# A convolution tap and the rests of f moved to GpSimd, small passes joined on the array, and the down projection in two halves

### Which function is being tuned?

```python
h = rmsnorm(x, pre_mix_norm)
z = h @ w_in + b_in
aq, ak, av, mq, mk, mv, mo, mi, mf, gates = jnp.split(z, SPLIT_POINTS, axis=-1)
ya = windowed_gqa_attention(aq, ak, av, attn_sink)          # heads reshaped
ym = bidirectional_mlstm(mq, mk, mv, mo, mi, mf, mlstm_norm)
merged = sigmoid(g_att) * (ya @ w_att_branch) + sigmoid(g_mlstm) * (ym @ w_mlstm_branch)
x = x + rmsnorm(merged @ w_out, post_mix_norm)
h2 = rmsnorm(x, pre_ffn_norm)
a, gate = jnp.split(h2 @ w_ffn_up, 2, axis=-1)              # 2 x 2816 channels
a = centred_depthwise_conv(a, ffn_conv_w, ffn_conv_b)       # three taps along the rows
f = jax.nn.gelu(a, approximate=True) * gate
x = x + rmsnorm(f @ w_ffn_down, post_ffn_norm)
```

### What does the change do?

- VectorE keeps the first tap. GpSimd multiplies the third tap into a buffer, adds it to `conv`, and computes the rest of f (`fl`). The gate product follows two tiles behind instead of one, the parts of f three instead of two.
- The down projection takes output tiles 0 to 3 first, two f per weight unit, and then tiles 4 to 7 each over all f. The sums of the first four are read one unit apart. The weights are packed in that order on the host.
- The squares of the 8 output tiles are added on VectorE, so that TensorE sums two tiles instead of eight; the same for pairs of tiles in the mLSTM heads.
- The 2 extra rows of the attention values are computed in four column groups of the array and then added by one product with `pick`. The 8 + 8 rows that are spread over all partitions are taken by four row groups of the array at a time, and ScalarE reads them in four passes instead of six.

```diff
 def down_tiles(n):
 
-    return [divmod(j, FT) for j in range(KT * n, KT * (n + 1))]
+    if n < FT // 2:
+        return [(d, f) for f in (2 * n, 2 * n + 1) for d in range(KT // 2)]
+    return [(KT // 2 + j // FT, j % FT) for j in range(KT * (n - FT // 2), KT * (n - FT // 2 + 1))]
 
 
 def last_down(d):
 
-    return (FT * (d + 1) - 1) // KT
+    return FT // 2 - 1 if d < KT // 2 else FT // 2 + (FT * (d + 1 - KT // 2) - 1) // KT
+
+
+def sum_at(d):
+
+    return last_down(d) + (d if d < KT // 2 else 0)
...
+            pool.wait_ge(dve_done, V.at("hw", KT - 1))
+            did(nc.gpsimd.memset(mmc[:], 0.0), "mmc0")
...
+            def f_rest(f):
+                pool.wait_ge(act_done, A.at("fh", f))
+                did(nc.gpsimd.tensor_tensor(fp[:, f, 1], fw[:, f % 4], fp[:, f, 0].bitcast(F32), ALU.subtract), "fl", f)
+
+            for f in range(FT):
+                pool.wait_ge(dve_done, V.at("asum", f))
+                did(nc.gpsimd.tensor_scalar(tmp[:, f % 2, 0:NY], af[:, f % 4, 2:2 + NY], col(C_CW + 2 * FT + f), None, ALU.mult),
+                    "tap2", f)
+                pool.wait_ge(dve_done, V.at("tap0", f))
+                pool.wait_ge(pool_done, G.at("tap2", f))
+                did(nc.gpsimd.tensor_tensor(cv[:, f % 4], cv[:, f % 4], tmp[:, f % 2, 0:NY], ALU.add), "taps", f)
+                if f >= 3:
+                    f_rest(f - 3)
+            for f in range(FT - 3, FT):
+                f_rest(f)
...
             def spread():
-                for b in range(6):
-                    act.wait_ge(pe_done, T.at("spread", b))
-                    r0 = 3 * (b % 3)
-                    m = min(3, 2 * HEADS - r0)
-                    src = ps[:, 2 + b, 0:m * NT].rearrange("p (r t) -> p r t", r=m)
-                    if b < 3:
-                        did(nc.scalar.activation(nm[:, r0:r0 + m], src, ACT.Copy, scale=-1.0), "nm", b)
-                    else:
-                        did(nc.scalar.activation(en[:, r0:r0 + m], src, ACT.Exp, scale=-1.0), "en", b)
+                by_half = [x[:].rearrange("p (d h) t -> p d h t", d=2) for x in (nm, en)]
+                most = [ps[:, 2 + 2 * w:4 + 2 * w, 0:(HEADS - 1) * NT].rearrange("p d (h t) -> p d h t", t=NT) for w in range(2)]
+                act.wait_ge(pe_done, T.at("spread", 1))
+                did(nc.scalar.activation(by_half[0][:, :, 0:HEADS - 1], most[0], ACT.Copy, scale=-1.0), "nm", 0)
+                did(nc.scalar.activation(by_half[1][:, :, 0:HEADS - 1], most[1], ACT.Exp, scale=-1.0), "en", 0)
+                act.wait_ge(pe_done, T.at("spread", 2))
+                did(nc.scalar.activation(by_half[0][:, :, HEADS - 1], ps[:, 6:8, 0:NT], ACT.Copy, scale=-1.0), "nm", 1)
+                did(nc.scalar.activation(by_half[1][:, :, HEADS - 1], ps[:, 6:8, NT:2 * NT], ACT.Exp, scale=-1.0), "en", 1)
...
             def gelu(f):
-                act.wait_ge(dve_done, V.at("taps", f))
+                act.wait_ge(pool_done, G.at("taps", f))
...
+                if f >= 3:
+                    f_parts(f - 3)
...
+                if c == CH_M:
+                    dve.wait_ge(pe_done, T.at("va_parts"))
...
+            def head_sum(h):
+                dve.wait_ge(act_done, A.at("squ", h))
+                did(TT(sqo[:, ET * h], sqo[:, ET * h], sqo[:, ET * h + 1], ALU.add), "hsum", h)
...
-            def taps(f):
-                cf, a = cv[:, f % 4], af[:, f % 4]
+            def tap(f):
                 dve.wait_ge(act_done, A.at("middle", f))
-                did(STT(cf, a[:, 0:NY], col(C_CW + f), cf, ALU.mult, ALU.add), "tap0", f)
...
-            def f_rest(f):
-                dve.wait_ge(act_done, A.at("fh", f))
-                did(TT(fp[:, f, 1], fw[:, f % 4], fp[:, f, 0].bitcast(F32), ALU.subtract), "fl", f)
-
             for f in range(FT):
                 a_sum(f)
                 rest_after(2 * f)
-                taps(f)
+                tap(f)
                 gate_sum(f)
                 rest_after(2 * f + 1)
-                if f >= 1:
-                    gated(f - 1)
                 if f >= 2:
-                    f_rest(f - 2)
+                    gated(f - 2)
+            gated(FT - 2)
             gated(FT - 1)
...
+            def square_sum(d):
+                dve.wait_ge(act_done, A.at("sqf", d))
+                if d > 1:
+                    dve.wait_ge(dve_done, V.at("fsum", d - 1))
+                did(TT(sqo[:, 0, 0:NY], sqo[:, 0, 0:NY], sqo[:, d, 0:NY], ALU.add), "fsum", d)
+
             for n in range(FT):
                 for d in range(KT):
-                    if last_down(d) == n:
+                    if sum_at(d) == n:
                         out_sum(d)
+                    if 0 < d < KT - 1 and sum_at(d) + 1 == n:
+                        square_sum(d)
...
+                if c == CH_M:
+                    for k in range(KT):
+                        j = k % 4
+                        i = nc.tensor.matmul(ps[32 * j:32 * j + 32, 2 + c % 2, 0:GROUPS * HD], xw[:, k, a:a + 32], wv[k // 4][:, k % 4],
+                                             start=k < 4, stop=k >= 4, skip_group_check=True, tile_position=(0, 32 * j))
+                    did(i, "va_parts")
+                    continue
                 for k in range(KT):
-                    i = mm(ps[0:m, 2 + c % 2, 0:GROUPS * HD], xw[:, k, a:a + m], wv[k // 4][:, k % 4], k == 0, k == KT - 1)
+                    i = mm(ps[:, 2 + c % 2, 0:GROUPS * HD], xw[:, k, a:a + m], wv[k // 4][:, k % 4], k == 0, k == KT - 1)
                 did(i, "va", c)
+                if c == CH_M + 1:
+                    pe.wait_ge(dve_done, V.at("va_parts"))
+                    did(mm(ps[0:2, 7, 0:GROUPS * HD], pick[:, 0:2], pt[:, 0, 0:GROUPS * HD], True, True), "va", CH_M)
...
             def spread():
                 pe.wait_ge(act_done, A.at("sel"))
-                for b in range(6):
-                    r0 = 3 * (b % 3)
-                    for r in range(r0, min(r0 + 3, 2 * HEADS)):
-                        row = ROWS * (b // 3) + 32 * (r // HEADS) + r % HEADS
-                        i = mm(ps[:, 2 + b, (r - r0) * NT:(r - r0 + 1) * NT],
-                               ident[0:2 * ROWS, row:row + 1].to_broadcast([2 * ROWS, P]), sel[:], True, True)
-                    did(i, "spread", b)
+
+                def row(j, h, bank, c):
+                    q = slice(32 * j, 32 * j + 32)
+                    return nc.tensor.matmul(ps[:, bank, c * NT:(c + 1) * NT], ident[q, 32 * j + h:32 * j + h + 1].to_broadcast([32, P]),
+                                            sel[q], start=True, stop=True, skip_group_check=True, tile_position=(32 * j, 0))
+
+                last = HEADS - 1
+                for j in range(2):
+                    i = row(j, last, 6 + j, 0)
+                did(i, "spread", 0)
+                for h in range(last):
+                    for j in range(4):
+                        i = row(j, h, 2 + j, h)
+                did(i, "spread", 1)
+                pe.wait_ge(pe_done, T.at("spread", 0))
+                for j in range(2, 4):
+                    i = row(j, last, 4 + j, 1)
+                did(i, "spread", 2)
...
             def head_squares(h):
-                pe.wait_ge(act_done, A.at("squ", h))
-                for e in range(ET):
-                    i = mm(ps[:, 2 + h, 0:NT], ones[:], sqo[:, ET * h + e], e == 0, e == ET - 1)
-                did(i, "ss_head", h)
+                pe.wait_ge(dve_done, V.at("hsum", h))
+                did(mm(ps[:, 2 + h, 0:NT], ones[:], sqo[:, ET * h], True, True), "ss_head", h)
...
-            def out_squares(d):
-                pe.wait_ge(act_done, A.at("sqf", d))
-                return mm(ps[:, down_bank(0), 0:NY], ones[:], sqo[:, d, 0:NY], d == 0, d == KT - 1)
...
-                        pe.wait_ge(dve_done, V.at("fl", f))
+                        pe.wait_ge(pool_done, G.at("fl", f))
...
-                for d in range(KT - 1):
-                    if last_down(d) + 2 == n:
-                        out_squares(d)
-            did(out_squares(KT - 1), "ss_out")
...
+            pe.wait_ge(dve_done, V.at("fsum", KT - 2))
+            mm(ps[:, down_bank(0), 0:NY], ones[:], sqo[:, 0, 0:NY], True, False)
+            pe.wait_ge(act_done, A.at("sqf", KT - 1))
+            did(mm(ps[:, down_bank(0), 0:NY], ones[:], sqo[:, KT - 1, 0:NY], False, True), "ss_out")
...
-    units += list(w_down.reshape(FT, P, KT, P).transpose(2, 0, 1, 3).reshape(FT, KT, P, P).transpose(0, 2, 1, 3)
-                  .reshape(FT, P, KT * P))
+    wd = w_down.reshape(FT, P, KT, P)
+    units += [np.concatenate([wd[f, :, d] for d, f in down_tiles(n)], axis=1) for n in range(FT)]
```

More of the change, by code:

```diff
@@ L251, in build @@
     rel_x = at("rel_extra", [NX, KEYS])
+    o_sqw = off[0]
     sqw = at("squares_window", [P, 2, KEYS])
@@ L256, in build @@
     zy = at("forget", [P, 3, TILES, 2 * HEADS])
-    mmc = at("max_cols", [P, TILES, 2, ROWS])
+    mmc = at("max_cols", [P, TILES, 2, P // 2], o_sqw)
     oh = at("one_hot", [P, TILES_S * NS + TILES_P * NP])
```

(89 more changed lines are left out.)

### What did one profiled run look like?

One profiled execution on the slowest core, in us unless ns is written; L12 is line 12 of the kernel. 1 busy time (PEld: TensorE's weight loads), 2 busy tenths in 40 slices (PEclk: granted clock), 3 DMA queues, 4 the chain that ended last, 5 costly groups with the idle time before them and its releaser, 6 DMA issues.

```text
span 566.1 us, 9873 instructions; the slowest of 8 cores (558.3 to 566.1 us)
## 1 busy us (share of the span) xinstructions
PE 522.5 (92%) x3942; PEld 483.9 (85%) x3942; DVE 338.8 (60%) x589; ACT 259.2 (46%) x536; POOL 65.6 (12%) x65
## 2 busy tenths in 40 slices
PE   2999999999989899998999999999859999997993
PEld 3889887789867879998989999999859899996993
DVE  3553473511754784999689312310575899998953
ACT  2774750013360764554624521310644677777540
POOL 1300000020000004899100000011000000000002
PEclk9999999989999999998999999999979999997997
DMA  8999961123442525222572206767633967879701
GB/s 236 316 296 307 329 232 41 38 74 112 147 152 76 186 75 202 97 75 76 174 235 76 75 1 209 273 196 222 222 143 84 344 243 244 314 251 341 228 1 47
DMA packets 30749, 98.93 MB, mean 175 GB/s; under 512 B 3552, under 2 KB 7648, under 8 KB 30704
## 3 DMA queue, kind: packets, MB, share of 16 engines
q1 hardware_dynamic: 30704, 98.31, 52.2%
HBM read 97.63 MB, written 0.66 MB: 174 GB/s over the span
## 4 chain that ended last, share of the span: by engine, by line
PE 73%; DVE 9%; ACT 7%; DMA 6%; issue 3%; POOL 0%; POOLq 0%; SPq 0%; DVEq 0%; ACTq 0%
PE ps L1413 68%; DMA ring<-w 6%; PE ps L1564 2%; ACT s_main L650 2%; DVE a_weights_s L1210 2%; PE ps L1616 1%; DVE unit_rest L1280 1%; ACT unit_leading L814 1%; DVE exponents L1125 1%; PE ps L1603 1%; PE ps L1450 1%; ACT s_extra L653 1%; DVE a_weights_parts L1221 1%; DVE s_main L1066 1%; DVE a_weights_s L1212 0%
## 5 line engine op out<-in xcount | busy, mean ns | idle before, releaser
L1280 DVE TENSOR_TENSOR unit_rest<-ring,unit_leading 128x1024 bf16<-128x1024 f32 x59 | 71.7, 1219 | 16.0 <-ACT unit_leading L814 15.1
L1413 PE MATMUL ps<-h_own,ring 128*128 128x164 f32 x512 | 76.5, 306 | 1.4 <-ACT tanh_gates L601 0.6
L1413 PEld LDWEIGHTS ps<-h_own,ring 128*128 128x128 f32 x512 | 71.8, 190 | 5.7 <-issue 4.9
L814 ACT ACTIVATE unit_leading<-ring 128x1024 fp32r<-128x1024 f32 x59 | 61.8, 1049 | 23.9 <-PE ps L1413 15.5
L1413 PE MATMUL ps<-h_ffn_parts,unit_leading 128*128 128x328 f32 x296 | 55.7, 335 | 4.7 <-DVE h_ffn_parts L1313 3.6
L1413 PEld LDWEIGHTS ps<-h_ffn_parts,unit_leading 128*128 128x128 f32 x296 | 47.4, 199 | 5.1 <-ACT h_ffn_parts L836 3.9
L1413 PE MATMUL ps<-a_weights_parts,x_leading 128*128 128x260 f32 x256 | 43.8, 286 | 1.6 <-ACT a_weights_parts L768 1.6
L1413 PEld LDWEIGHTS ps<-a_weights_parts,x_leading 128*128 128x128 f32 x256 | 35.7, 188 | 2.1 <-ACT a_weights_parts L768 2.0
L1413 PE MATMUL ps<-f_parts,unit_leading 128*128 128x324 f32 x176 | 34.2, 337 | 3.6 <-DVE f_parts L1365 3.6
L480 POOL TENSOR_SCALAR masks<-positions,const_cols 128x130 f32<-128x130 f32 (+1 forms) x10 | 14.2, 1416 | 180.8 <-PE ps L1643 94.3
L1413 PE MATMUL ps<-q_times_wk_leading,x_leading 128*128 128x260 f32 x128 | 33.6, 283 | 0.0
(11 more groups left out here) (275 smaller groups left out, 1046.9 us busy)
## 6 DMA issues: line engine op xcount, KB each, us to landing
ring<-w SPq DMA_DIRECT2D x150, 512.0 KB, 5.5
ring<-xg SPq DMA_DIRECT2D x18, 512.0 KB, 7.2
ring<-xv SPq DMA_DIRECT2D x10, 512.0 KB, 5.1
x_window<-xw SPq DMA_DIRECT2D x4, 386.0 KB, 12.8
x_window<-xg SPq DMA_DIRECT2D x2, 512.0 KB, 11.6
x_own<-xo SPq DMA_DIRECT2D x1, 656.0 KB, 5.5
yt<-y_out SPq DMA_DIRECT2D x1, 405.0 KB, 2.4
yt<-y_out SPq DMA_DIRECT2D x1, 243.0 KB, 2.1
```

The costliest lines, as they stand in the source:

```text
L814: did(nc.scalar.activation(hi_of(q), raw(q), ACT.Copy), "hi", q)
L1280: did(TT(lo_of(q), raw(q), hi_of(q).bitcast(F32), ALU.subtract), "lo", q)
L1413: return nc.tensor.matmul(out, lhs, rhs, start=start, stop=stop, skip_group_check=True)
```

### What were the times without the change?

| | |
|---|---|
| time, median of 3 runs | 568.52 us (566.15 to 569.48) |
| the profiled execution | 567.86 us, span 566.1 us |
| busy: TensorE, its weight loads, VectorE, ScalarE, GpSimd | 522.5, 483.9, 338.8, 259.2, 65.6 us |
| DMA | 98.93 MB, mean 175 GB/s |
| chain that ended last | TensorE 73%, VectorE 9%, ScalarE 7%, DMA 6%, issue 3% |
| longest wait of TensorE from 515.8 us on | 3.9 us, for `f_parts` of line 1365 |

### What did the forecast say?

TensorE was taken to set the feed-forward pace almost everywhere, VectorE just behind. Stall 2 + clock 1.5 + small products 3.5 = 7 us gained, giving 561.5 us, range 556 to 568; chance of faster by over 0.5%: 0.74.

### Faster or slower?

New time over old: 1.0129, so slower.

The changed kernel takes 575.69 us (median of 4 runs, 573.29 to 577.42), against 569.0 us before (4 runs, 566.15 to 570.56) in the same comparison: ratio 1.0129, 95% interval 1.0096 to 1.0163. It is slower. The profiled execution took 577.09 us, its slowest core 575.1 us (core 1); before it was 567.86 and 566.1 us (core 7).

A forecast was written before the change was run, and what follows sets the result against it.

The forecast's parts named there:

- the stall at the down projection: Feed-forward part: TensorE stood still 3.84 us for the last rests of f; about 2 us of it expected back.
- The wait foreseen at the down projection: The new order's first unit needs the gate of tile 19, which VectorE serves a tile later; no separate size given.
- The clock: After the down projection's stall, mean clock 0.84 for 19.2 us lost about 3.1 us; half, 1.5 us, expected back.
- GpSimd's contention: Feed-forward part: GpSimd's work slows VectorE's passes beside it, giving back 0.4 to 0.6 us per tile.
- the way to end slower: GpSimd holds VectorE's two-input passes throughout, over 1 us per tile; about 573 us; slower by over 0.5%: chance 0.11.
- the worse case: GpSimd holding VectorE over 1 us per tile: late weight rests, down-projection stall some 12 us, about 573 us.
- The small products: Row spread, output squares and two extra rows on TensorE: some 5 us less, perhaps 3.5 us showing at the end.
- The prediction's own factors: Small products: row spread 4.6 us to about a third, extra rows 3.6 to a half, squares 3.9 to a quarter.
- ScalarE's longer passes: A wait expected to reduce the small products' gain, leaving some 5 us less; no separate size given.
- the squares' share: Output squares' part of the small-product gain: 3.9 us to fall to a quarter; its visible share not given separately.
- these two terms: Feed-forward part: about 2 us back from the down-projection stall and 1.5 us from the clock's loss.

### Why was the prediction wrong?

The prediction was 561.5 us (556 to 568) and faster; the kernel took 575.69 us and was slower by 1.29%.

**The main cause of the measured outcome.** The change puts the gate product f two tiles behind the tile in work instead of one. For every third tile the gate isn't first summed out of its PSUM bank, the buffer into which TensorE writes it; the gate product reads it there, so the bank is taken until then, and the up product four tiles on needs it. TensorE waited 14.6 us for f in the changed kernel, 10.3 us of it inside the up projection, where it had waited 0.2 us. That this delay is the cause is shown from three sides: with the product put back to one tile behind, and all else of the change kept, the kernel took 560.02 us; with the delay kept and the gate copied out of its bank, it took 557.72 us, with no wait for f on any core; and with the delay alone in the kernel before (gate product, parts and rests of f one tile later, nothing on GpSimd), that kernel slowed from 567.53 to 577.7 us, with 9.8 us of waits for f.

**The step that failed.** The prediction's term for the stall at the down projection: 3.84 us before, of which "about 2 us back". It saw that VectorE serves the gate of a tile one tile later, but counted this only at the first unit of the down projection, for tile 19, and put the cost inside the up projection at nothing. The same dependence stands there: the bank of tile f is needed by tile f + 4, and for tiles 1, 4, 7, ... it is released by the gate product. Between the VectorE pass that held the product and that tile, TensorE had the work of two tiles before and of one now, while ScalarE and the weight ring must also deliver; in three of six such places on the slowest core it wasn't enough. Instead of 2 us back, TensorE waited 10.3 us there. A stopped TensorE also holds back the slots that ScalarE and VectorE need: VectorE's wait for leading parts of the weights rose from 3.5 to 19.9 us. The wait foreseen at the down projection came too, with 4.3 us where 3.84 us had been, so nothing of it came back.

**The clock.** Before, TensorE's mean granted clock was 0.84 for 19.2 us behind the stall, about 3.1 us of work, and the prediction expected half of that back. Instead the clock, 1.00 in the middle of the up projection before, was 0.90, 0.93 and 0.92 in the three windows from 433 to 512 us, each with a stop in it. After the first stop, of 4.3 us, eight products took 2.56 us at a granted clock of 0.50, and 1.45 once it was 1.00 again (levels of 1.2 and 2.4 GHz). Window lengths times the missing clock give about 10 us after and 6 us before, so I estimate 4 us from it. The idle time of TensorE rose by 10.5 us (14.7 us in the windows from 417.8 to 525 us, 4.2 us in those from 420.9 to 515.8 us before). Together that is 14.5 us; 12.1 us were lost in this part. The squares of the output, 2.9 us less of products, would account for the difference, which was not tried apart.

**GpSimd's contention.** The prediction put it at 0.4 to 0.6 us a tile, and named as the way to end slower that GpSimd holds VectorE's passes for its whole time, over 1 us a tile: about 573 us. With the banks freed by the copy, the passes of VectorE beside GpSimd grew from 1217 to 1297 ns (50 weight rests), 382 to 513 ns (22 taps) and 320 to 490 ns (22 gate products): 4.0 + 2.9 + 3.7 = 10.6 us, or 0.48 us a tile; in the changed kernel, whose VectorE waited more, the same sum gives about 0.26 us. The size was right, and the worse case did not come: that the time came out near its 573 us is chance. Contention wasn't what slowed the kernel: with the product put back to one tile behind, 560.02 us, all of GpSimd's work is still there. The Trainium skill ("SBUF — State Buffer", Who interferes with whom) says that the pair of ports that VectorE and GpSimd share is an exclusive lock, and that a VectorE instruction with two SBUF inputs contends with a GpSimd instruction that reads SBUF. The trace agrees for GpSimd: its multiplication of 162 columns took 0.70 us with no such VectorE pass beside it and 1.74 us when a weight rest of 1.25 us began 0.01 us after it. VectorE was busy for 112.9 us from the first up product to the last down product before and for 112.8 us with the copy, so the time of the passes that GpSimd took over was spent again, most of it in the longer passes. How much of the 557.72 us is owed to GpSimd's share, and how much to the new order of the down projection, was not tried and stays open.

**The small products.** Foreseen were 5 us, of which 3.5 us at the end. The spread of 16 rows fell from 4.6 to 1.5 us, the two extra rows from 3.6 to 1.1 + 0.6, the output's squares from 3.9 to 1.0: 8 us of busy TensorE time by these rows. The prediction's own factors (a third, a half, a quarter) add up to 7.8 us, so it set nearly 3 us aside for ScalarE's longer passes; TensorE's wait for them measured 0.39 us. From the start of TensorE's long run at about 75 us to the first attention scores, where 5 of the 8 us lie, the kernel took 61.30 us before and 58.60 after, 2.7 us less. Besides the 0.39 us, 8 float32 products of the mLSTM queries there (16 instructions) took 4.17 us instead of 2.50, at a granted clock that fell to 0.50 from 122 to 124 us. The clock falls so on six of the eight cores, and on three before, so it is not shown to come from the change. This term held, and was lost in the waits behind it.

**The gain on the feed-forward part** came only with the banks freed by the copy; the changed kernel itself lost 12.1 us there. With the copy, the stretch from the first up product to the last down product took 128.8 us, against 135.6 before: 6.8 us less, where 3.5 us and the squares' share were foreseen. TensorE's idle time in it fell from 4.2 to 2.2 us, and by the estimate above the clock's loss from 6.0 to 3.5 us, near the 2 and 1.5 us that were foreseen. So these two terms had about the right size for a kernel in which the bank is free, and the sum lacked the term for the bank.

### What carries over to other kernels?

When a step of a pipeline is moved later, list every buffer that its read or write releases, not only its result: a reader that takes its operand straight from a PSUM bank is also the bank's release. The cost of moving the gate product by one stage in a ring of four shows little in busy times (in the feed-forward part TensorE's rose from 131.5 to 133.1 us, and VectorE's fell from 112.9 to 108.5); it shows in the waits for the instruction that was moved. If the late step must stay, a copy of 0.3 us that frees the bank can be worth many times its cost: seven copies took 2.2 us of VectorE and brought 18 us (575.69 to 557.72 us, the two medians from separate comparisons).

### What did the hardware show unexpectedly?

The same GpSimd pass over 162 columns took from 0.69 to 1.75 us within one execution, by what VectorE did beside it; its mean rose from 1160 to 1417 ns when VectorE was kept busier. And VectorE's weight rests took up to 1.55 us beside GpSimd, against at most 1.23 us before. On the slowest core, each of TensorE's four stops for f (4.30, 2.93, 3.07 and 4.35 us) was followed by some us at a lower granted clock (0.50 for 4.1 us after the first; 0.75, 0.64 and 0.74 in 2.5, 4.8 and 5.6 us after the others), so that there a stop cost more than its own length.
